# A recurrence of 128-token halves turned into one pass of 64x64 units, with gate blocks between its levels

**Profiler page.** The page is one execution under the profiler, slowest core; times in us unless marked ns, Lnnn a source line. Parts: engine busy times, 40 slices in busy tenths (PEclk is TensorE's granted clock), DMA queues, the critical chain, the costliest instruction groups (busy, mean ns, idle before and its releaser), DMA issues.

```text
span 2203.6 us, 26444 instructions
## 1 busy us (share of the span) xinstructions
PE 1965.9 (89%) x9988; PEld 1656.0 (75%) x9994; DVE 1509.1 (68%) x1505; ACT 970.5 (44%) x842; POOL 129.2 (6%) x171
## 2 busy tenths in 40 slices
PE   2985977897999889977887999999999999999995
PEld 2854877876887768877776888888887888888884
DVE  4575744344554475444538999899998999889994
ACT  0121101114443222011115777677776777677773
POOL 0103111100000200122000000000000000000000
PEclk7977978899999989988988999999999999999998
DMA  8545640016553334800135999999998999999990
GB/s 324 180 181 191 220 171 1 1 45 224 180 187 133 116 115 140 290 1 1 39 115 205 361 366 373 339 333 375 361 370 305 364 365 372 348 328 373 362 372 32
DMA packets 220513, 504.54 MB, mean 229 GB/s; under 512 B 9809, under 2 KB 36561, under 8 KB 220321
## 3 DMA queue, kind: packets, MB, share of 16 engines
q1 hardware_dynamic: 207680, 458.69, 57.4%
q0 software_dynamic: 12768, 44.96, 5.9%
HBM read 502.56 MB, written 1.05 MB: 229 GB/s over the span
## 4 chain that ended last, share of the span: by engine, by line
PE 45%; DVE 4%; ACT 1%; issue 1%; DVEq 0%; ACTq 0%
PE ps L1726 13%; PE ps L1728 13%; PE ps L1727 13%; PE ps L1440 4%; DVE w_lo L1176 2%; PE ps L1742 1%; PE ps L1904 1%; ACT w_hi L737 1%; DVE merged L1418 0%; DVE scr L887 0%; DVE f_lo L1391 0%; ACT h L619 0%; DVE rstd L887 0%; PE ps L1888 0%; PE ps L1948 0%
## 5 line engine op out<-in xcount | busy, mean ns | idle before, releaser
L1176 DVE TENSOR_TENSOR w_lo<-ring,w_hi 128x2048 fp32r<-128x2048 f32 x369 | 840.1, 2290 | 144.7 <-ACT w_hi L737 144.6
L737 ACT ACTIVATE w_hi<-ring 128x2048 fp32r<-128x2048 f32 x369 | 707.6, 1919 | 321.8 <-PE ps L1728 318.9
L1726 PE MATMUL ps<-w_hi,f_hi 128*128 128x512 f32 x1072 | 426.4, 398 | 9.5 <-DVE f_lo L1277 7.4
L1728 PE MATMUL ps<-w_hi,f_lo 128*128 128x512 f32 x1072 | 419.5, 391 | 0.0
L1727 PE MATMUL ps<-w_lo,f_hi 128*128 128x512 f32 x1072 | 418.9, 391 | 0.0
L1440 PE MATMUL ps<-h,ring 128*128 128x256 f32 x1392 | 323.1, 392 | 11.6 <-ACT gate_r L606 6.0
L1440 PEld LDWEIGHTS ps<-h,ring 128*128 128x128 f32 x1392 | 272.8, 197 | 55.5 <-issue 7.5
L1726 PEld LDWEIGHTS ps<-w_hi,f_hi 128*128 128x128 f32 x1072 | 202.3, 189 | 51.4 <-issue 9.3
L1728 PEld LDWEIGHTS ps<-w_hi,f_lo 128*128 128x128 f32 x1072 | 202.0, 188 | 43.8
L1727 PEld LDWEIGHTS ps<-w_lo,f_hi 128*128 128x128 f32 x1072 | 202.5, 189 | 40.5
L1726 PE MATMUL ps<-w_hi,act_hi 128*128 128x512 f32 x536 | 213.7, 399 | 8.7 <-DVE act_lo L1192 7.9
(11 more groups left out here) (277 smaller groups left out, 1790.2 us busy)
## 6 DMA issues: line engine op xcount, KB each, us to landing
ring<-in_moe_w SPq DMA_DIRECT2D x336, 1024.0 KB, 7.0
wide<-in_ada_w POOLq DMA_DIRECT2D x84, 512.0 KB, 4.9
ring<-in_w_in SPq DMA_DIRECT2D x20, 2048.0 KB, 9.4
ring<-in_ffn_w SPq DMA_DIRECT2D x66, 512.0 KB, 4.6
ring<-in_w_o SPq DMA_DIRECT2D x4, 2048.0 KB, 10.8
ring<-in_ada_w SPq DMA_DIRECT2D x3, 2048.0 KB, 21.5
ring<-in_rwkv_proj SPq DMA_DIRECT2D x2, 2048.0 KB, 13.4
ring<-in_w_in SPq DMA_DIRECT2D x2, 1024.0 KB, 7.9
```

Of the source, the lines that this page charges most:

```text
L737: act.activation(w_hi[:, slot % N_SPLIT, :], pieces[:, slot, :], ACT.Identity).then_inc(hi_ready, 1)
L1176: dve.tensor_tensor(w_lo[:, slot % N_SPLIT, :], pieces[:, slot, :], w_hi[:, slot % N_SPLIT, :].bitcast(f32), ALU.subtract).then_inc(split_ ...
L1726: pe.matmul(dst, lh, rh, start=first, stop=False, skip_group_check=True)
L1728: return pe.matmul(dst, ll, rh, start=False, stop=last, skip_group_check=True)
```

**Starting point.**

- time, median of 3: 2201.97 us (2201.92 to 2203.88)
- the profiled execution: 2205.74 us, span 2203.6 us
- TensorE matmul busy: 1965.9 us (89%)
- VectorE busy: 1509.1 us (68%)
- ScalarE busy: 970.5 us (44%)
- one modulation step on VectorE (L909, 128x1024): 1.291 us
- one modulation load: 512 KB, 4.9 us to landing
- mean granted TensorE clock: 0.929

**Computes.**

```python
def step(state, inp):                    # 8 heads, state 64x64 each, 256 steps
    r_t, w_t, k_t, v_t, kk_t, a_t = inp
    sa = jnp.einsum('bhij,bhj->bhi', state, -kk_t)
    state = (state * w_t[:, :, None, :]
             + sa[..., None] * (kk_t * a_t)[:, :, None, :]
             + v_t[..., None] * k_t[:, :, None, :])
    return state, jnp.einsum('bhij,bhj->bhi', state, r_t)
...
g_p, g_c, g_r = jnp.split(jax.nn.sigmoid(z[..., OFF_GATE:OFF_VRES]), N_BRANCH, axis=-1)
merged = g_p * y_pool + g_c * y_conv + g_r * y_rwkv
x = x + gate * (merged @ w_o[l])
```

**Change tried.** The recurrence runs over all four chunks at once, in 64x64 units (8 heads x 4 chunks), each in one quadrant of TensorE's 128x128 array. The products of the three last steps of the state are prepared as 64x64 transition matrices, and only two dependent products of states remain. The gate blocks stand between the levels, with the branch output in the other half of the same PSUM bank. The fills of the weight ring, the convolution taps and the modulation's steps are put in other places; the third modulation's steps move behind the first layer's recurrence.

```diff
-            def wkv_half(l, hf):
...
-                        for b in range(4):
-                            h = 4 * g + b
-                            last = mm(ps_t[:, 512 * g + P * b:512 * g + P * b + P], lvl_l[:, h, :], tinv[:, h, :])
-                        last.then_inc(p_ps, 1)
...
+                quads = ((0, 0), (1, 1), (0, 1), (1, 0))
+                def products(first, lhs, rhs):
+                    for hf in range(NT):
+                        for b in range(4):
+                            for g, s in quads:
+                                last = mm(ps_t[rows(s), out_unit(first, g, hf, b)], lhs[rows(g), b, toks(hf, s)],
+                                          rhs[rows(g), b, toks(hf, s)])
+                def by_tokens(first, lhs, rhs, g):
+                    for hf in range(NT):
+                        for b in range(4):
+                            for s in range(2):
+                                last = mm(ps_t[rows(s), out_unit(first, g, hf, b)], lhs(s, g, hf, b), rhs(s, g, hf, b))
...
+                gate(l, "gate_p", 0)
+                gate(l, "gate_p", 1)
+                level(1)
+                gate(l, "gate_p", 2)
+                pe.wait_ge(ak_ready, 2 * (l + 1))
+                level_up(1)
+                gate(l, "gate_p", 3)
+                token_rows("tok_a", at_)
+                level(2)
...
+                for c in (1, 2):
+                    pe.wait_ge(s_ready, 3 * l + c)
...
+                            t = trans_t[rows(g), SEQ * (c - 1) + CH * b:SEQ * (c - 1) + CH * b + CH]
+                            last = mm(ps_t[rows(g), out_dims(1 + c, 0, b)], t, state_of(g, c - 1, b))
+                    last.then_inc(s_ps, 1)
+                    gate(l, "gate_c", c - 1)
```

On GpSimd and VectorE, the order around it:

```diff
-            for n in range(2 * KC):
+            for n in range(4):
                 ada_chunk(1, n)
             pooling(0)
...
-                    ada_steps(3 * KC - 8 * ADA_Z)
-                    conv_taps(l, 1 + TAPS0 * NB_RKV, CONV_K)
...
+                wkv(l)
                 rwkv_out(l)
                 for b in range(KC):
...
                     dve.tensor_tensor(merged[:, b, :], merged[:, b, :], tmp[:, :], ALU.add).then_inc(merged_ready, 1)
+                    ada_steps(1 - l)
                 for b in range(KC):
...
+                    ada_steps(2 - 2 * l)
```

More of the change, by code:

```diff
@@ L49 @@
 ADA_LEAD = 12
-C_ID, C_ONES, C_BONES, C_TRI_S, C_TRI_I, C_LOW0 = (P * i for i in range(6))
-C_LVL = 6 * P
-C_RANK = C_LVL + LEVELS * P
+C_ID, C_ONES, C_BONES, C_TRI_S, C_TRI_I = (P * i for i in range(5))
+C_EYE64, C_TRI_S64, C_TRI_I64, C_LOW0 = (5 * P + CH * i for i in range(4))
+C_LVL = 5 * P + 4 * CH
+C_RANK = C_LVL + LEVELS * CH
 C_IOTA = C_RANK + P
@@ L263, in places, with za_blocks, unit, block_of @@
             return first
[L265 to L268, removed]
+        ZD = places(lambda l: [("kk", 4), ("bonus", 4), ("mean", 4), ("var", 4), ("y_rwkv", KC), ("w_o", KC)])
+        def za_blocks(l):
+            run = lambda name, first, n: [(l, name, b) for b in range(first, first + n)]
+            order = run("pc", 0, 6) + run("z", 0, NB_RKV + 1 + l) + run("a", 0, 4) + run("g", 0, 4)
+            order += run("vres", 0, 4 * l) + run("gate_r", 0, 4)
+            order += run("gate_p", 0, 4) + run("tok_a", 0, 2)
+            order += run("gate_p", 4, 2) + run("tok_v", 0, 2)
+            order += run("gate_p", 6, 2) + run("akv", 0, 2) + run("mean_c", 0, 1)
+            order += run("gate_r", 4, 2) + run("var_c", 0, 1) + run("gate_r", 6, 2)
+            order += run("gate_c", 0, 2) + run("mods", 0, 1) + run("gate_c", 2, KC - 2)
+            return order
+        ZA = {key: n for n, key in enumerate(za_blocks(0) + za_blocks(1))}
+        Z_ORDER = list(ZA)
+        BY_DVE, BY_BOTH = ("mean_c", "var_c", "mods"), ("gate_p", "gate_c")
+        ACT_DONE, DVE_DONE = {}, {}
+        for key in ZA:
+            if key[1] not in BY_DVE:
+                ACT_DONE[key] = len(ACT_DONE) + 1
+            if key[1] in BY_DVE + BY_BOTH:
+                DVE_DONE[key] = len(DVE_DONE) + 1
         ZMIX = (0, NB_RKV + 1)
-        T_INC = 4 * LEVELS
+        T_INC = 4 * (LEVELS - 1)
         SMALL = (16 * 10, 16 * 18)
-        def head_col(h):
-            return P * (h % 4) + 64 * (h // 4)
+        def unit(g, hf, b):
+            return CH * (8 * g + 4 * hf + b)
+        def block_of(t, hf):
+            return t[:, :, P * hf:P * hf + P]
         cst_in, par_in, x_in_tok, small_in = sem("cst_in"), sem("par_in"), sem("x_in_tok"), sem("small_in")
@@ L562, in pooling, with level_masks, levels @@
                     src = dst
[L564 to L574, removed]
+            def level_masks(l, m):
+                for g in range(2):
+                    if m == 1:
+                        pool.wait_ge(ltm_ready, 2 * l + g + 1)
+                    else:
+                        pool.wait_ge(p_ps, (l * (LEVELS - 1) + m - 2) * 2 + g + 1)
+                    c, at = C_LVL + m * CH, slice(512 * g, 512 * g + 512)
+                    pool.tensor_tensor(lvl_l[:, at].rearrange("p (n w) -> p n w", w=CH),
+                                       ltm[:, at].rearrange("p (n w) -> p n w", w=CH),
+                                       cc(c, CH).unsqueeze(1).broadcast_to([P, 8, CH]), ALU.mult
+                                       ).then_inc(lvl_ready, 1)
+            def levels(l, li, at, end):
+                for m in range(LEVELS):
+                    if m < LEVELS - 1:
+                        level_masks(l, m + 1)
+                    n = min(at + BACK_ADA[l][m], end)
+                    for j in range(at, n):
+                        ada_chunk(li, j)
+                    at = n
+                for j in range(at, end):
+                    ada_chunk(li, j)
             for n in range(ADA_LEAD, 3 * KC):
@@ L671, in mixer @@
                 for b in range(KC // 2):
-                    evac(gate_r[:, b, :], ACT.Sigmoid)
+                    gate(l, "gate_r", b)
                 act.wait_ge(pool_ps, l + 1)
@@ new lines, in mixer, with gate @@
+                for b in range(5, KC):
+                    gate(l, "gate_c", b)
+            def gate(l, name, b):
+                if name == "gate_r":
+                    evac((l, name, b), gate_r[:, b, :], ACT.Sigmoid)
+                    return
+                j = b + KC * (name == "gate_c") + 2 * KC * l
+                if j >= 2:
+                    jl, jc, jb = (j - 2) // (2 * KC), (j - 2) // KC % 2, (j - 2) % KC
+                    act.wait_ge(zy_done, DVE_DONE[jl, ("gate_p", "gate_c")[jc], jb])
+                evac((l, name, b), sg[:, b % 2, :], ACT.Sigmoid)
@@ new lines, in _, with back_work, units, wkv @@
+            tap = [0] * DEPTH
+            def back_work(l, m):
+                n = BACK_TAPS[l][m]
+                first = 1 + TAPS0 * NB_RKV + tap[l]
+                conv_taps(l, first, first + n)
+                tap[l] += n
+                ada_steps(BACK_ADA[l][m])
+            def units(a):
+                return a.rearrange("p (n w) -> p n w", w=CH)
+            def wkv(l):
+                tri_s, tri_i, low0, lvl0, eye8 = (
+                    cc(c, CH).unsqueeze(1).broadcast_to([P, 8, CH]) for c in (C_TRI_S64, C_TRI_I64, C_LOW0, C_LVL, C_EYE64))
+                eye16 = cc(C_EYE64, CH).unsqueeze(1).broadcast_to([P, 16, CH])
+                eye4 = cc(C_EYE64, CH).unsqueeze(1).broadcast_to([P, 4, CH])
+                def part(a, g):
+                    return units(a[:, 512 * g:512 * g + 512])
+                def decay(c):
+                    return chunk_decay[:, :].rearrange("p (b c) -> p b c", b=4)[:, :, c:c + 1].broadcast_to([P, 4, CH])
+                def quarter(b, i):
+                    return bank(b)[:, SEQ * i:SEQ * i + SEQ].rearrange("p (n w) -> p n w", w=CH)
+                def state_of(c):
+                    return units(c_dec[:, SEQ * c:SEQ * c + SEQ])
+                base = l * T_INC
+                dve.wait_ge(amat_ps, 3 * l + 1)
+                for g in range(2):
+                    dve.tensor_tensor(part(ltm, g), units(bank(4 + g)), tri_s, ALU.mult).then_inc(ltm_ready, 1)
+                for g in range(2):
+                    ins = dve.tensor_tensor(part(tinv_t, g), units(bank(4 + g)), lvl0, ALU.mult)
+                link(ins)
+                dve.wait_ge(amat_ps, 3 * l + 2)
+                for g in range(2):
+                    ins = dve.tensor_tensor(part(tinv, g), units(bank(2 + g)), low0, ALU.mult)
+                link(ins)
+                dve.tensor_tensor(units(tinv), units(tinv), eye16, ALU.add).then_inc(t_ready, 1)
+                dve.tensor_tensor(units(tinv_t), units(tinv_t), eye16, ALU.add).then_inc(t_ready, 1)
+                dve.wait_ge(amat_ps, 3 * l + 3)
+                for g in range(2):
+                    dve.tensor_tensor(part(ak_t, g), units(bank(6 + g)), tri_s, ALU.mult).then_inc(ak_ready, 1)
+                gated(l, "gate_p", 0)
+                back_work(l, 0)
+                gated(l, "gate_p", 1)
```

(171 more changed lines are left out.)

559 lines of the change are left out of this document (248 added, 311 removed).

**Forecast.** TensorE was taken to set the pace, though not at full rate. Savings of 86 + 20 + 10 less 10 us of loss gave 106 us, so 2096 us, range 2035 to 2145; faster 0.90.

**Effect.** The edit saved 7.4% of the run time.

The changed kernel takes 2037.88 us (median of 4, 2036.04 to 2044.73) against 2201.94 us: a ratio of 0.926, with a 95% interval of 0.9237 to 0.9282. That is 164 us less. The profiled execution has a span of 2042.9 us against 2203.6 us. TensorE is busy 1871.6 us, 94 us less, so 66 of the 161 us that the span lost were idle time.

What follows compares the result with a forecast made beforehand.

Steps and rivals of the forecast that it cites:

- 86 us for the recurrence of both layers: Recurrence: dropping the second pass and zero quarters saves 24 us, filled gaps 19 us, 43 us a layer.
- 20 us for two waits of the first layer: First layer: TensorE's waits of 16.0 us for pooling and 13.8 us for modulation sums shrink, counted as 20 us.
- 10 us for a better clock: TensorE: a better granted clock, from 0.73 to 0.88 in the first layer's recurrence, gives some 10 us.
- 10 us of loss at the first layer's projections: Layer 0's two output projections: 24 modulation steps, 31 us on VectorE, and 12 MB of loads may cost 10 us.
- The step that failed: New recurrence: no two quadrants work at once, so 1,860 instructions take about 95 us of TensorE against 119.
- The gaps: First layer's recurrence: gate blocks fill the 30.7 us idle except 12 us left open, gaining 19 us a layer.
- The other side: Recurrence: 64x64 instructions cost a fixed 0.1 us each, 186 us a layer, ending near 2235 us; slower was given 0.07.
- The milder rival: Recurrence: diagonal quadrants overlap, and the time ends near 2030 us; no separate chance was given.

Runs made afterwards that it cites:

- the kernel with both edits: The changed kernel with the products of the levels and the token products sorted by quadrant, and gate blocks ahead of the recurrence: 2122.06 us, ratio 0.963.

**Why the prediction was right in its direction and too small in its size.**

The forecast was 2096 us, 106 us less, and the kernel came out at 2038 us, 164 us less and near the fast end of the range of 2035 to 2145 us. Its terms were: 86 us for the recurrence of both layers, 20 us for two waits of the first layer, 10 us for a better clock, and 10 us of loss at the first layer's projections.

**The main cause of the gain** is that the recurrence became cheap on TensorE, and the largest single part of that which could be switched off is that 64x64 products in different quadrants of the array run at once: 31 us of TensorE in each layer, 39 to 66 us of the kernel's time. In the second layer, from the decays to the last gating, the time fell from 261.0 to 188.8 us. 44.6 us of this were busy time and 27.4 us idle time of TensorE. With the products of the levels and those between tokens sorted so that neighbours share a quadrant, and nothing else altered, the 64x64 groups of that layer took 86.2 us in place of 54.9, and the kernel 39 us more (2081 us); with the gate blocks in front of the recurrence as well it took 2122 us, of which the sorting was 66 us, a low clock in one place included. The two parts together account for 81 of the 164 us. The other half is what is left with neither of them: fewer and smaller products made once instead of twice, and the waits below. That is argued from the program and the traces; no run separated these further. The forecast for a layer was 43 us and half of the clock's 10, 48 us; the second layer's stretch gained 72.2.

**The step that failed** is the sentence "I take it that no two quadrants work at once". It priced 1,860 instructions at 0.051 us, 95 us a layer. With these 1,408 of 1,792 instructions sorted, the recurrence's TensorE groups come to 86.2 us and about 5 us of transposes, 91 us, close to that, so the count was right, and the price fits lone quadrants, by luck, as shown below; in the changed order the same work takes 54.9 and 6.5, about 61 us. Measured from start to start at full clock, one instruction costs 0.050 us where neighbours share a quadrant, 0.030 us where two take turns, and 0.015 us where four do (with the gate blocks in front, 128 instructions start over the 1.91 us from 826.11 to 828.02):

```profile
826.11 2.10 PE L1568 MATMUL ps<-scr 64*64 64x64 f32 x128
828.02 1.11 PE L1568 MATMUL ps<-scr,rkv 64*64 64x64 f32 x64
```

The Trainium skill, in "TensorEngine Tiling (Array Packing)", section Key Properties, says that tiles of the array operate independently and can load weights and multiply in parallel. The sorted and the unsorted order agree with it here, with a gain of 1.7 for two and 3.3 for four rather than 2 and 4.

The error could have been seen before. The price came from one row of the kernel before: 128 instructions of 64x64 in 6.5 us. They are the updates of the state, and by the code their neighbours already lie in two quadrants in turn, which share their rows and differ in their columns. They ran partly at full and partly at half clock. Two stretches of the second layer, 32 such instructions in each, show this:

```profile
989.00:990.50 1.50, 1.15 (x32) 1.01 (x32) 0.25 (x2) 0.00 (x0) 0.00 (x0) 1.00 0.00 0
993.60:995.40 1.80, 1.80 (x32) 1.74 (x32) 0.00 (x0) 0.75 (x2) 0.00 (x0) 0.50 0.00 0
```
The first 32, at a clock of 1.00, take 1.15 us less one instruction's own duration of 0.22 us, 0.030 us each; the second 32, at 0.50, take 1.97 us from 993.56 us on, less 0.31 us, 0.054 us each. The row's 0.051 averaged the two with the durations of the last ones. So it was the price of two quadrants at a mixed clock, and that it lies near the 0.050 us of one quadrant at full clock is luck. The row gave it away by its mean duration of 275 ns, where the same shape lasts 218 ns at full clock in its own minimum. A rate from a group is only as good as the clock of the stretch in which the group ran.

A second reading erred the other way. The prediction compared its 95 us with all 119 us that TensorE was busy from 300 to 450 us. That stretch also held work that the change only moves:

```profile
L1440 PE MATMUL ps<-h,ring 128*128 128x256 f32 x29 | 6.6, 379 | 0.0
L1440 PE MATMUL ps<-cst,wide 128*128 128x1 f32 x23 | 5.0, 352 | 0.0
L1440 PE MATMUL ps<-scr,cst 128*128 128x256 f32 x16 | 4.5, 403 | 1.1 <-DVE scr L1105 0.8 <-DVE scr L1117 0.2 <-DVE scr L1112 0.2
```
These are gate blocks, modulation sums and the norm of the output, 16.1 us. The recurrence itself took about 103 us, and 103 - 61 = 42 us is near the 44.6 us measured; at the prediction's price only 8 us of its 24 us of TensorE time would have been left.

**The gaps.** The prediction called the recurrence "a chain of matmul, copy, matmul, add, and nothing fills its gaps" and counted 19 us of idle a layer. The idle that went was 27.4 us in the second layer, so the size was small, and the reason was only partly right. The levels themselves have hardly any gaps: with the gate blocks moved in front, each but the first ran its 192 instructions in 5.9 us without idle, and that kernel lost only 15 us. In the kernel before, the levels' additions held TensorE for 5.3 us in a layer, and the largest wait was at another place: 15.9 us, two times 8 us, in front of a transpose:

```profile
947.32 1.11 PE L1639 MATMUL ps<-cst,rkv 128*128 128x128 f32 x4 [8.00 <-DVE wide L1074]
948.22 8.77 PE L1440 MATMUL ps<-scr 128*128 128x128 f32 x56
...
963.85 6.53 PE L1440 MATMUL ps<-scr 128*128 128x128 f32 x56
```
It waited for the copy of an earlier transpose by VectorE, which stood behind twelve steps of masks in VectorE's program (937.5 to 946.6 us). The new kernel has two gate blocks there, and half the volume of masks.

**The waits of the first layer.** The prediction took 20 us for the waits of 16.0 us (pooling) and 13.8 us (modulation sums). The first layer gained 107.6 us in the stretch where the second gained 72.2 us, 35.4 us more. A part of this is no gain. One set of 24 modulation sums only moved: TensorE's time for them in this stretch fell from 19.1 to 7.4 us, and 6.3 us came up between the feed-forward part and the second layer's decays, a stretch that grew by 3.8 us. The stretch before the first layer's decays grew by 7.2 us. Less these two, 24.4 us are left, an estimate from the differences of stretches, against the 20 us forecast; no run separates them. The two waits also were not two causes. With the pooling moved ahead in the kernel before, alone, the wait for it vanished, the wait for the modulation sums grew from 11.5 to 22.1 us, and the time did not change (ratio 0.9998, 0.9988 to 1.0007). What sets this place is VectorE, whose modulation steps, paced by their loads, and 36 taps of 18.6 us stood ahead of its first gate product. The change put this work between the levels; of the waits for sums and taps 0.9 us, for the taps, are left in the new kernel's first layer.

**The clock.** The 10 us were right in sign. The granted clock rose from 0.85 to 0.94 in the first layer's stretch and from 0.91 to 0.95 in the second's. Before, the wait of 8 us shown above was followed by half speed: in its rows, 56 instructions take 8.77 us behind the wait and 6.53 us later, and the clock was 0.50 from 947.3 to 953 us. After the change a wait ahead of a slow stretch is left at one place in each layer. In the first layer TensorE is idle for 3.5 and 2.7 us near 282 to 290 us, and the clock is at its lower level, 1.2 GHz, from 284 to 294 us:

```profile
284.00:294.00 10.00, 5.83 (x83) 5.31 (x86) 5.47 (x8) 1.94 (x4) 0.66 (x2) 0.50 0.73 275
294.00:300.00 6.00, 5.99 (x308) 5.36 (x305) 3.02 (x8) 0.45 (x1) 0.00 (x0) 0.98 0.02 5
```

Idle time is not the only thing that went before the lower level. It was also granted from 318 to 322 us (0.50), with TensorE busy all the time, behind 48 instructions of one column each that had kept it busy for 7.4 us.

**The loss at the projections.** 24 modulation steps beside them were priced at 10 us. From the first product of the last projection to the feed-forward part the first layer takes 7.8 us more (43.3 to 51.1 us), with VectorE busy 31.3 us and the loads at 259 GB/s; TensorE is busy 38.2 us there in place of 33.8 with as many instructions, at a clock of 0.83 in place of 0.94. A loss that was not counted is 7.2 us before the decays in the first layer. The pooling, which now stands earlier, makes it: with the pooling alone moved ahead in the kernel before, the copy of the decays also started 7.4 us later, at 175.7 us, and in both kernels TensorE's wait for `lora_in`, an input of the steps before the decays, grew from 5.6 to 9.7 us. These two losses come to 15.0 us in place of 10.

**The other side**, a fixed cost of 0.1 us for each small instruction, was refuted: 0.015 to 0.050 us. Its time did not follow from its terms either: 67 us more in each layer, with the other terms as they were, give about 2278 us (2202 + 134 - 38 - 20 - 10 + 10), not 2235. The milder rival that the prediction named, overlapping quadrants with a time near 2030 us, is the case that came true, within 8 us, though the prediction gives no working for that time.

**What to carry to other kernels.**

Small products are priced by the order in which their quadrants follow one another: let neighbours lie in different quadrants (a pair with common rows and a diagonal pair both took 0.030 us here), four in turn where the data allows it, and measure by the distance of starts at a known clock. Before filling the gaps of a chain, look at where its idle stands; here it was not in the levels but in front of a copy that queued behind the masks. Two waits in a row on one engine can hang on the same late worker, and taking away the first then only lengthens the second.

**What the runs showed of the hardware.**

- A 64x64 float32 instruction of 64 columns, at a granted clock of 1.00, starts every 0.050 us behind one in the same quadrant, every 0.030 us where two quadrants take turns (a diagonal pair in the levels, a pair with common rows in the state updates of the kernel before), and every 0.015 us where all four do. At half clock the pair with common rows needs 0.054 us.
- Going back and forth between 128x128 gate blocks and 64x64 units costs little: the first of 64x64 starts 0.30 us behind the last of 128x128 (205.15 to 205.45 us), where those of 128x128 follow one another every 0.22 us, and the last of 128x128 is by the profile still under way to 205.53 us.
- Behind an idle time of 3.5 us the clock was at half speed for 10 us (5.8 us of them busy, a second wait of 2.7 us among them); with the levels and the token products sorted by quadrant, without those waits, the same stretch from 275 to 330 us was granted 1.00 in place of 0.81.
- In the kernel with both edits the clock fell to 0.55 from 299.7 to 314 us, while TensorE was busy all the time and only 0.78 us idle ahead of it. The second layer of the same run did the same work at 1.00 from 855 to 940 us. No run here shows why.
